# A two-layer recurrent trunk: the work between the layers ordered by halves of 512 tokens, the final norm with tokens on the partitions, and loads of tokens and embeddings issued earlier

### Which function is being tuned?

```python
# layer 0
u = rmsnorm(h, norm_w[0]) @ w_in              # a_x, a_gate, b_z, b_xbc, b_dt
a_out = rg_lru(causal_conv(a_x)) * silu(a_gate)
b_out = group_rmsnorm((ssd_scan(...) + b_d * bx) * silu(b_z)) * b_norm_w
h = h + concat(a_out, b_out) @ w_out
h = h + sigmoid(h @ ple_gate[0]) * (p[0] @ ple_proj[0])
# layer 1
q, fx, v, gate = split(rmsnorm(h, norm_w[1]) @ c_w_in)
o = hgrn2_scan(q, k(fx), v, g(fx))            # 16 heads, chunkwise
h = h + (head_rmsnorm(o) * c_norm_w * silu(gate)) @ c_w_out
h = h + sigmoid(h @ ple_gate[1]) * (p[1] @ ple_proj[1])
y = rmsnorm(h, norm_f)
# also returned: the last states and the last three rows before each convolution
```

### What was edited?

The phases ple, norm and store are gone as phases. A list (`seam_order`) gives one order of steps for the stretch behind each layer, and TensorE, ScalarE and VectorE walk the same list: output projection by halves of 512 tokens (oh), the bf16 cast of each pair of feature blocks (hb), the gate and embedding matmuls (pg), squares (sq), the root (rs), the normed tokens (xn) or the output (y), and behind pass 0 the transposes and norm of the next pass's tokens (x, sq0, rs0, xn0). A similar list (`start_order`) replaces the phases at the start. The first half's last cast in layer 0 (hq) and the transposes of the embeddings (pt) move into branch B and layer_c. Projections wait for each normed block of each half. In the final norm the sum of squares is taken with the squares as the stationary operand, so that the root stands per token on the partitions, h is transposed first, and one VectorE instruction multiplies by root and weight (wnf) as it leaves PSUM. The row outputs of the end are transposed under the last output projection. The second half of layer 1's output projection (c_out 2, 3) is done by token halves. Buffers: three yo instead of two, four half-size squares, separate pin and pTl for the layers, two PSUM banks (N) kept for the sums; pin and xin are loaded while the layer ahead still runs or right at its end.

```diff
-    GROUPS = {"P": (0, 2), "A": (4,), "O": (6,), "Q": (0, 2, 4, 6)}
-    SINGLES = {"one": (0, 1, 2, 3, 4, 5, 6, 7), "S": (4, 5, 6, 7)}
+    GROUPS = {"P": (0, 2), "A": (4,), "O": (6,), "Q": (0, 2, 4, 6), "Y": (0, 2, 4)}
+    SINGLES = {"S": (4, 5, 6, 7), "R": (0, 1, 2, 3, 4, 5), "N": (6, 7)}
     def __init__(self, pairs, marks, counts):
         self.pairs, self.marks, self.counts = pairs, marks, counts

...
+def seam_order(ps, layer):
+    halves = (0, 1) if layer else (1,)
+    out = []
+    for n, u in enumerate(halves):
+        for c in range(4):
+            out += [(6.4 * n + 1.6 * c, "oh", u, c), (6.4 * n + 1.6 * c + 1.5, "hb", u, c)]
+            if ps == 1 and u and c % 2:
+                out.append((6.4 * n + 1.6 * c + 0.1, "os", 0, c))
+    p0 = 6.4 * len(halves)
+    for u in range(2):
+        out += [(p0 + 8 * u + c, "pg", u, c) for c in range(8)] + [(p0 + 8 * u + c + 2.5, "sq", u, c) for c in range(8)]
+        out.append((p0 + 8 * u + 11.0, "rs", u, 0))
+        if layer:
+            out += [(p0 + 8 * u + 11.4 + 1.2 * j, "y", u, j) for j in range(4)]
+        else:
+            out += [(p0 + 8 * u + 11.2 + 0.2 * c, "xn", u, c) for c in range(8)]
+    if ps == 1:
+        out += [(p0 + 6.0, "pts", 0, 0), (p0 + 6.1, "hbs", 0, 0), (p0 + 16.2, "pgs", 0, 0), (p0 + 18.7, "ns", 0, 0), (p0 + 25.0, "xs" if layer == 0 else "ys", 0, 0)]
+        if layer:
+            out += [(1.0 + 0.9 * k, "row", 0, k) for k in range(len(LAST))]
+    elif layer:
+        for u in range(2):
+            x0 = p0 + 16.3 + 8.0 * u
+            out += [(x0 + 0.5 * c, "x", u, c) for c in range(8)] + [(x0 + 0.5 * c + 1.5, "sq0", u, c) for c in range(8)]
+            out.append((x0 + 6.5, "rs0", u, 0))
+            out += [(x0 + 6.7 + 0.2 * c, "xn0", u, c) for c in range(8)]
+    return [(st, u, i) for _, st, u, i in sorted(out)]
...
+def start_order():
+    out = [(4.0, "vt", 0, 0), (9.0, "xs", 0, 0), (9.1, "ns", 0, 0), (16.0, "xns", 0, 0)]
+    for u in range(2):
+        out += [(5 * u + 0.5 * c, "x", u, c) for c in range(8)] + [(5 * u + 0.5 * c + 1.5, "sq0", u, c) for c in range(8)]
+        out += [(5 * u + 6.5, "rs0", u, 0)] + [(5 * u + 6.7 + 0.2 * c, "xn0", u, c) for c in range(8)]
+    out += [(9.2 + 0.3 * j, "st", 0, j) for j in range(7)]
+    return [(st, u, i) for _, st, u, i in sorted(out)]
...
+            def proj_normed(pb, wt, fcol, ps, w):
+                for u in range(2):
+                    for kc in range(8):
+                        normed(ps, w, u, kc)
+                        i = T.matmul(pb[:, 512 * u:512 * u + 512], lhsT=wt[:, kc, fcol:fcol + 128], rhs=xnT[:, kc, 512 * u:512 * u + 512], start=kc == 0, stop=kc == 7)
+                return i
...
+            def square_sum(ps, w, u, c):
+                if w == 2:
+                    if c == 7:
+                        pb = bank.take("nrm", ps, w, u, group="N")
+                        pe.wait_ge(*bank.emptied())
+                        pe.wait_ge(*a_sq.at(ps, w, u, 7))
+                        for j in range(4):
+                            for k in range(8):
+                                i = T.matmul(pb[:, j:j + 1], lhsT=sqall[:, k, 128 * j:128 * j + 128], rhs=onesB[:, 0:1], start=k == 0, stop=k == 7)
+                        i.then_inc(*p_nrm.up(ps, w, "ss", u))
+                    return
+                if c == 0:
+                    pb = bank.take("nrm", ps, w, u, group="N")
+                    pe.wait_ge(*bank.emptied())
+                    pe.wait_ge(*d_con.at("onesB"))
+                pb = bank.of("nrm", ps, w, u)
+                pe.wait_ge(*a_sq.at(ps, w, u, c))
+                T.matmul(pb[:, :], lhsT=onesB[:], rhs=sq[:, c % 4, :], start=c == 0, stop=c == 7).then_inc(*p_nrm.up(ps, w, u, c))
...
+            def seam(ps, layer):
+                for st, u, c in seam_order(ps, layer):
+                    if st == "oh":
+                        out_half(ps, layer, c, u)
+                    elif st == "os":
+                        out_samples(layer, c)
+                    elif st == "pg":
+                        key, pkey = ("ple_g", 2 * layer + c // 4, ps), ("ple_p", layer, ps)
+                        pe.wait_ge(*weight_here(key))
+                        pb = bank.take("pg", ps, layer, u, c)
+                        pe.wait_ge(*bank.emptied())
+                        for kc in range(8):
+                            pe.wait_ge(*a_hb.at(ps, layer, u, kc // 2))
+                            i = T.matmul(pb, lhsT=weight(key)[:, kc, (c % 4) * 128:(c % 4 + 1) * 128], rhs=xnT[:, kc, 512 * u:512 * u + 512], start=kc == 0, stop=kc == 7)
+                        i.then_inc(*p_pg.up(ps, layer, u, c))
+                        pe.wait_ge(*weight_here(pkey))
+                        pe.wait_ge(*a_pt.at(ps, layer, u))
+                        pb = bank.take("pp", ps, layer, u, c)
+                        pe.wait_ge(*bank.emptied())
...
+                    elif st == "sq":
+                        square_sum(ps, layer + 1, u, c)
+                    elif st == "ns":
+                        square_sum_samples(ps, layer + 1)
+                    elif st == "y":
+                        j = 4 * u + c
+                        pb = bank.take_pair("Y", "y", ps, j)
                         pe.wait_ge(*bank.emptied(0))
                         pe.wait_ge(*bank.emptied(1))
+                        pe.wait_ge(*d_ple.at(ps, 1, u, 7, 1))
+                        for k in range(8):
+                            i = T.transpose(pb[:, k * 128:(k + 1) * 128], hT[:, k, j * 128:(j + 1) * 128], identF[:])
+                        i.then_inc(*p_y.up(ps, j))
...
+                    elif st == "x":
+                        x_block(1, u, c)
+                    elif st == "sq0":
+                        square_sum(1, 0, u, c)
...
+            def h_bf16(ps, layer, u, c2):
+                act.wait_ge(*d_out.at(half_of(layer)[0], ps, 1, c2, u))
+                A.copy(out=xnT[:, 2 * c2:2 * c2 + 2, 512 * u:512 * u + 512], in_=hT[:, 2 * c2:2 * c2 + 2, 512 * u:512 * u + 512]).then_inc(*a_hb.up(ps, layer, u, c2))
...
+            def normed(ps, w, u, c):
+                dve.wait_ge(*a_nrm.at(ps, w, u, "exp"))
+                tl = slice(512 * u, 512 * u + 512)
+                V.scalar_tensor_tensor(out=xnT[:, c, tl], in0=hT[:, c, tl], scalar=vcol("norm_w", 8 * w + c), in1=rstd[:, tl], op0=ALU.mult,
+                                       op1=ALU.mult).then_inc(*d_xn.up(ps, w, u, c))
...
+                    elif st == "y":
+                        j = 4 * u + c
+                        dve.wait_ge(*p_y.at(ps, j))
+                        dve.wait_ge(*a_nrm.at(ps, 2, u, "exp"))
+                        dve.wait_ge(*wf_in.at(ps))
+                        if j > 2:
+                            dve.wait_ge(*y_out[j % 3].at(ps, j - 3))
+                        else:
+                            for k in range(2):
+                                dve.wait_ge(*(sS_out[k].at(30 + k) if ps == 0 else hS_out[k].at(15)))
+                        pb = bank.of("y", ps, j)
+                        V.scalar_tensor_tensor(out=yo[j % 3][:], in0=pb, scalar=rsy[:, j:j + 1], in1=wnf[:], op0=ALU.mult, op1=ALU.mult).then_inc(*d_y.up(ps, j))
+                        bank.empty(dve, "y", ps, j)
...
+            def load_p(ps, layer):
+                r0 = ps * TH
+                Q.dma_start(out=pin[layer][:], in_=D["pp"][layer, r0:r0 + TH, :].rearrange("(j p) f -> p j f", p=128)).then_inc(*p_in.up(ps, layer))
...
+            load_x(0)
+            Q.dma_start(out=xsn[:], in_=D["xs"][:, :]).then_inc(*xs_in.up(0))
             setup()
-            ended("sp", "setup")
-            enter(sp, "setup")
             states()
-            ended("sp", "states")
-            before = "states"
+            ended("sp", "start")
             for ps in range(2):
-                enter(sp, before)
-                if ps == 1:
-                    sp.wait_ge(*y_out[0].at(0, NCH - 2))
-                    sp.wait_ge(*y_out[1].at(0, NCH - 1))
-                phase0(ps)
-                ended("sp", ("x", ps))
                 enter(sp, ("a", ps))
                 Q.dma_start(out=wbn[:], in_=D["b_norm_w"].rearrange("(o h) -> o h", o=1).partition_broadcast(128)).then_inc(*wn_in.up(ps))
+                load_p(ps, 0)
                 enter(sp, ("b", ps))
-                ple(ps, 0)
-                ended("sp", ("ple", ps, 0))
-                enter(sp, ("nrm", ps, 1))
+                if ps == 1:
+                    Q.dma_start(out=psn[:], in_=D["psm"][0]).then_inc(*ps_in.up(0))
                 layer_c(ps)
-                ended("sp", ("c", ps))
                 enter(sp, ("c", ps))
-                ple(ps, 1)
-                ended("sp", ("ple", ps, 1))
+                Q.dma_start(out=wnf[:], in_=D["norm_f"].rearrange("(o h) -> o h", o=1).partition_broadcast(128)).then_inc(*wf_in.up(ps))
+                if ps == 0:
+                    load_x(1)
+                else:
```

(51 more changed lines are left out.)

808 lines of the change are left out of this document (423 added, 385 removed).

### What did one profiled run look like?

The page is one execution under the profiler, slowest core; times in us unless marked ns, Lnnn a source line. Parts: engine busy times, 40 slices in busy tenths (PEclk is TensorE's granted clock), DMA queues, the critical chain, the costliest instruction groups (busy, mean ns, idle before and its releaser), DMA issues.

```text
span 2436.4 us, 31217 instructions; the slowest of 8 cores (2425.3 to 2436.4 us)
## 1 busy us (share of the span) xinstructions
PE 1692.0 (69%) x10554; PEld 895.8 (37%) x10554; DVE 1357.1 (56%) x2004; ACT 1104.5 (45%) x1504; POOL 416.7 (17%) x297
## 2 busy tenths in 40 slices
PE   2678675676777677757659966658577777876584
PEld 2334232333444334433324423324344443444333
DVE  1354468644577745752534547754467774577444
ACT  1476636433445524532338744533455552455132
POOL 1000000000455544400000000000133332233100
PEclk9899886788888889868769987779888887988687
DMA  9013320054555376322421431024265437544302
GB/s 164 1 18 53 61 35 1 1 86 45 79 97 89 70 99 100 74 43 52 102 88 18 70 61 18 1 44 61 44 112 104 100 85 113 99 91 92 65 18 101
DMA packets 230578, 161.87 MB, mean 66 GB/s; under 512 B 8515, under 2 KB 222831, under 8 KB 230358
## 3 DMA queue, kind: packets, MB, share of 16 engines
q0 software_dynamic: 114448, 80.26, 24.6%
q1 hardware_dynamic: 115974, 79.61, 12.3%
HBM read 204.60 MB, written 35.82 MB: 99 GB/s over the span
## 4 chain that ended last, share of the span: by engine, by line
PE 48%; DVE 22%; issue 12%; ACT 10%; DMA 6%; POOL 1%; DVEq 1%; SPq 1%; ACTq 0%; POOLq 0%
PE pb L582 17%; PE pb L735 7%; PE pb L896 5%; PE pb L970 3%; PE pb L857 3%; PE pb L810 3%; DVE c_rs L1918 2%; DVE c_U L1904 2%; DVE c_kt L1878 2%; DVE c_B L1851 1%; DVE xnT L1567 1%; PE pb L678 1%; ACT sq L1145 1%; ACT xnT L1334 1%; DVE mixT L1929 1%
## 5 line engine op out<-in xcount | busy, mean ns | idle before, releaser
L582 PE MATMUL pb<-xnT,wb 128*128 128x512 bf16 (+1 forms) x3104 | 622.9, 356 | 47.3 <-DVE xnT L1567 24.3
L582 PEld LDWEIGHTS pb<-xnT,wb 128*128 128x128 bf16 x3104 | 270.8, 102 | 373.1 <-issue 132.0
L735 PE MATMUL pb<-mixT,wb 128*128 128x512 bf16 x768 | 191.5, 410 | 51.5 <-DVE mixT L1661 19.6
L970 PE MATMUL pb<-wb,xnT 128*128 128x256 bf16 x1024 | 126.6, 286 | 63.7 <-DVE xnT L1567 27.3
L896 PE MATMUL pb<-xnT,wb 128*128 128x512 bf16 (+1 forms) x640 | 141.6, 357 | 18.4 <-ACT xnT L1334 18.4
L1668 DVE TENSOR_TENSOR hT<-hT,pb 128x1024 f32<-128x1024 f32 x48 | 58.5, 1219 | 154.6 <-PE pb L735 154.6
L735 PEld LDWEIGHTS pb<-mixT,wb 128*128 128x128 bf16 x768 | 78.4, 104 | 155.7 <-issue 83.3
L970 PEld LDWEIGHTS pb<-wb,xnT 128*128 128x128 bf16 x1024 | 103.8, 102 | 85.2 <-issue 65.9
L988 PE MATMUL pb<-identB,c_kt 128*128 128x128 bf16 x256 | 30.0, 290 | 127.0 <-DVE mixT L1929 118.0
L1873 DVE SCALAR_TENSOR_TENSOR c_q<-c_q,c_B 128x1024 bf16<-128x1024 bf16 x32 | 72.9, 2279 | 54.6 <-ACT c_B L1415 54.6
L1783 DVE TENSOR_TENSOR plesg<-plesg,pb 128x512 f32<-128x512 f32 (+1 forms) x80 | 46.6, 583 | 101.3 <-ACT plesg L1342 99.8
(11 more groups left out here) (308 smaller groups left out, 3570.9 us busy)
## 6 DMA issues: line engine op xcount, KB each, us to landing
wb<-c_w_in POOLq DMA_DIRECT2D x64, 512.0 KB, 13.0
wb<-ab_w_in POOLq DMA_DIRECT2D x18, 1024.0 KB, 14.1
hs_S<-sc SPq DMA_DIRECT2D x32, 512.0 KB, 4.9
cs<-hs_S SPq DMA_DIRECT2D x32, 512.0 KB, 4.2
xin<-xp SPq DMA_DIRECT2D x4, 2048.0 KB, 11.5
wb<-ab_w_out POOLq DMA_DIRECT2D x8, 1024.0 KB, 9.5
wb<-ple_gate POOLq DMA_DIRECT2D x8, 1024.0 KB, 8.9
s_S<-sbs SPq DMA_DIRECT2D x32, 256.0 KB, 2.9
```

The source lines that it names most:

```text
L582: i = T.matmul(pb[:, 0:tn], lhsT=w[:, kc, fcol:fcol + 128], rhs=src[:, kc, t0:t0 + tn], start=kc == 0, stop=kc == kcs - 1)
L735: i = T.matmul(pb[:, t0:t0 + 512], lhsT=w[:, k, (c % 4) * 128:(c % 4) * 128 + 128], rhs=mixT[:, slots[k], t0:t0 + 512], start=k == 0, stop ...
L970: i = T.matmul(pb[:, j * 256:(j + 1) * 256], lhsT=xnT[:, kc, t0:t0 + 128], rhs=wv[:, kc, :], start=kc == 0, stop=kc == 7)
```

### How long did it take before?

| Quantity | Value |
|---|---|
| median of 3 runs | 2443.06 us |
| the profiled execution | 2437.55 us, span 2436.4 us on its slowest core |
| PE busy | 1692.0 us, 69% |
| DVE busy | 1357.1 us, 56% |
| ACT busy | 1104.5 us, 45% |
| POOL busy | 416.7 us, 17% |
| chain that ended last | PE 48%, DVE 22%, issue 12%, ACT 10%, DMA 6% |
| start of the kernel to the first projection matmul | 0 to 89.73 us |
| second pass: first projection matmul | 1264.54 us |
| end of the last output projection of the first pass | 1120.6 us |
| the same of the second pass, and the end of the span | 2319.9 us, 2436.4 us |

### Faster or slower?

Change in run time: -5.4%.

The changed kernel takes 2315.61 us, the median of 4 runs (2304.7 to 2445.94), against 2439.65 us before in the same session. The ratio is 0.9462, with a 95% interval of 0.9417 to 0.9508: 5.4% faster, about 131 us. The profiled execution took 2313.82 us, its slowest core (core 5) spans 2312.5 us and its fastest 2278.5 us.

A forecast was written before the change was run, and what follows sets the result against it. TensorE was held up by stages run one after another over all 1024 tokens. Savings of 26 us in each of two passages, 64, 42 and 30 make 188; less new stalls, net about 160: 2283 us, between 2245 and 2325.

The forecast's parts named there:

- The step that failed: Layer 0 to layer 1 passages: about 36 us gate, 4 sums and transposes, 4 tail instead of 71; 26 us off each.
- strongest way to end slower: Single order: table load of 1.28 us at all 64 gate steps, transpose waits adding 100 us; 2465 us; chance of slower 0.02.
- The table loads: In four passages, one load for the logarithm and another for the sigmoid cost about 4 us each passage.
- The turn: predicted 64 us off: Between the two token groups, the stretch falls from 144 us to about 80, 64 off.
- The end: predicted 42 off: After the last output projection, 117 us falls to about 65; row transposes under the projection cost about 10; 42 off.
- The start: predicted 30 us: At the kernel's start of 90 us, loading tokens first and dropping phase barriers gives about 30 us.
- The other costs: Casts and transposes put into branch B, where ScalarE is also wanted, cost about 10 us in all.

### Why was the prediction right in its time and wrong in one step?

The forecast was 2283 us, in a range of 2245 to 2325; measured were 2315.61 us, and a ratio of 0.9462 (0.9417 to 0.9508).

**The main cause of the gain** is that TensorE stands idle for less time at the start (up to the first projection), at the turn (from the last head norm of pass 0 to the first projection of pass 1) and at the end (from the last head norm on): these three fell from 86.5 to 51.3 us, from 179.2 to 121.8 and from 155.1 to 118.2 (medians over the cores), 130 us together. The passages between the layers (from the last transpose of branch B to the first value matmul of layer 1) gave 14 us more. These parts of the change were priced:

- The tokens are loaded early. With both token loads put back late the kernel took 2353.15 us, ratio 0.9628, which makes them worth about 40 us, 25 in the start and 17 in the turn. Put back in a kernel without the overlap of squares and norms they cost 35 us, a ratio of 0.9566 instead of 0.9422.
- The gate starts right behind the output projection, since the embeddings are transposed beforehand and the casts are made by halves. With that alone put back the kernel took 2344.32 us, ratio 0.9606, so it is worth 35 us, 6 to 11 in each of four places: both passages, the turn and the end. Put back beside late tokens and whole passes of 1024 tokens it cost 45 us, a ratio of 0.9752 instead of 0.9566.
- With these two, the overlap of squares and norms, and the early row transposes all undone the kernel took 2376.49 us, ratio 0.9752. The 60 us that it keeps are 25 in the turn, 27 in the end and 10 in the start. By the order of TensorE's instructions about 24 of them lie between the output projection and the end of the gate, where TensorE had waited 12.59 and 6.46 us for the embeddings before, and about 25 behind the gate, where the final norm per token and its store stand. No run took these apart.
- The overlap of squares, norms, outputs and next tokens with the gate is worth nothing as built. Without it the kernel took 2306.04 us, ratio 0.9438.

**The step that failed: 26 us off each of the two passages from layer 0 to layer 1, 22 after the table loads set against them.** They gave 5.8 and 7.9 us. The prediction had the work nearly right (36 us of gate and 4 us of sums; 16 steps of 2.38 us are 38) and took it that TensorE would run through it. It ran in steps of 3.52 us instead, because each sum of squares stood in TensorE's order right behind a gate whose sigmoid ScalarE does before that square. Each step was thus one round trip between the two engines: the sum waited for ScalarE, and the next gate stood behind the sum. With the sums one step later on TensorE alone, the kernel took 2263.61 us, ratio 0.9278, and the passages 62.3 and 65.2 us: 25 and 29 us off the kernel before, which is what was predicted for the change itself. So built, the overlap is worth 14 us in each passage against whole passes of 1024 tokens (75.9 and 79.2 us). The prediction named waits in the single order as its strongest way to end slower, but priced them only as 100 us together with a table load at every step. What it lacked was to write down, for one gate step, which entry of each engine stands ahead of which.

**The table loads.** The prediction set 4 us against each of four places for the two table loads around a root: one ahead of the logarithm, one ahead of the next sigmoid. In the middle of the passage TensorE waited 3.89 and 2.26 us for the squares behind them, together 4.2 us more than the 0.98 us of an ordinary step.

```profile
527.24 0.60 ACT L1533 ACTIVATE plesg<-pb 128x512 f32<-128x512 f32 x1 [2.67 <-PE pb L1017]
527.86 1.28 ACT L1301 ACT_TABLE_LOAD   x1
529.15 0.60 ACT L1301 ACTIVATE rstd<-pb 128x512 f32<-128x512 f32 x1
529.84 0.63 ACT L1319 ACTIVATE rstd<-rstd 128x512 f32<-128x512 f32 x1
530.38 0.61 ACT L1284 ACTIVATE sq<-hT 128x512 bf16<-128x512 f32 x1
...
534.68 1.28 ACT L1533 ACT_TABLE_LOAD   x1 [3.70 <-PE pb L1017]
```

```profile
531.13 0.58 PE L703 MATMUL pb<-sq,onesB 128*128 128x512 bf16 x1 [3.89 <-ACT sq L1284]
...
537.24 0.58 PE L703 MATMUL pb<-sq,onesB 128*128 128x512 bf16 x1 [2.26 <-ACT sq L1284]
```

With the sums one step later the same two loads left a single wait of 1.51 us, so most of this price, too, was the round trip.

```profile
522.85 0.38 PE L703 MATMUL pb<-sq,onesB 128*128 128x512 bf16 x1 [1.51 <-ACT sq L1284]
```

The squares between sigmoids brought no load, as the prediction took from the kernel before. The Trainium skill (ScalarE: Activation LUTs, "Table sets: the hidden batching unit") says that the logarithm and the exponential share one set; the trace agrees, with one load of 1.28 us ahead of both.

**The turn: predicted 64 us off, 60 after its table loads, measured 57. The end: predicted 42 off, 38 after them, measured 37.** The removal of the waits and of the scaling was right in size. What the turn lacks is small. Under the gate TensorE waits 3.2 us on core 5, most of it because VectorE's 1.28 us for an output block lengthens the gate step that it falls into:

```profile
1120.51 0.59 PE L664 MATMUL pb<-pTl_c,wb 128*128 128x512 bf16 x2 [1.24 <-DVE yo L2016]
1120.94 1.04 PE L1059 MATMUL pb<-identF,hT 128*128 128x128 f32 x8
1121.81 1.89 PE L1017 MATMUL pb<-xnT,wb 128*128 128x512 bf16 x8
1124.29 0.59 PE L664 MATMUL pb<-pTl_c,wb 128*128 128x512 bf16 x2 [0.59 <-DVE yo L2016]
```

Behind the gate, from 1131 us to the first projection at 1176.21 us, it waits 19.7 us in thirteen waits, most of them for the squares of the next tokens and for the scaling of the output blocks, and the granted clock there is 0.73. That is the largest idle time left in the turn.

In the end the overlap changes little: 118.2 us with the outputs under the gate and 116.3 us with whole passes and the row transposes last. The row transposes, moved under the projection at a predicted cost of 10 us there, cost the same in either place.

**The start: predicted 30 us, measured 35.** With the late token load it is 76.0 us, so 25 us are the load. The other 10 stand beside the missing barriers and merged small instructions, which no run undid.

**The other costs.** About 10 us were set for casts and transposes moved into branch B. Branches A and B grew by 2.1 and 1.1 us, and with those casts and transposes taken out of branch B again they took 418.9 and 377.2 us, no less than with them: the cost was nothing.

A cost that the prediction did not have: TensorE waits 3 to 19 us, by core, for the embeddings of layer 1 in pass 1, whose transposes were put inside the last heads while their load is issued behind those of the samples' last states. The heads of pass 1 took 551.5 us instead of 548.3. With the transposes moved behind the heads they took 544.8, and the kernel 2298.91 us, ratio 0.9416, whose interval overlaps that of the changed kernel.

So the time came near, 131 us off against 160. The passages were 30 us short of what they were to give. The other misses cancelled, which is luck: the turn and the end gave 4 less, the start 5 more, branches A and B cost 7 less, and the heads of layer 1, at which the forecast set nothing, took 7.

### What carries over to other kernels?

When several engines walk one list of steps, write out one steady step and mark, for every wait, the entry that each engine has ahead of it. Here TensorE's sum c needed ScalarE's square c and stood right behind gate c+2, while ScalarE did the sigmoid of gate c+2 before square c: so the sum waited for the gate that had just ended, in every step. Skew the order by engine, one step later where the result is consumed; here that was worth 45 us without any change in work. And price early loads, the gap between one stage and the next, and the overlap inside the stages one by one: here the first two gave 40 and 35 us, while the overlap gave nothing until its order was skewed.

### What did the runs show of the hardware?

A short ring of waits between two engines hides well in busy time: in the passage the granted clock was 0.93, as high as in any of the four stretches shown, and TensorE was busy 60.05 of 81 us, and yet 20 us of it could be had. The clock did rise where idle time went: the passage before ran at 0.83, the turn at 0.75 (174 us, with 107.14 us of TensorE work) and the end at 0.81, the changed ones at 0.93, 0.88 and 0.92, and the turn now counts 93.90 us of busy time. The start ran at 0.91 both before and after. So part of the gain in the passages, the turn and the end comes with the clock, and the terms above contain it.

The load of 1 MB of embeddings took by core 9.6 to 24.2 us from issue to landing in pass 1, where it is issued right behind two loads of the samples' states, and 7.5 to 8.7 us in pass 0, so a median over both passes says little about the wait for it. On core 5 the DMA engines were busy for a share of 0.96 from 2140 to 2170 us, around the load of pass 1, and 0.56 from 1005 to 1020 us, around that of pass 0.
